# A hybrid attention block: head pairs across the key groups, scores in two 64-row tiles

## The diff under test

Heads h and h + 8 form a pair, one from each key group; the host reorders the columns of the query and gate weights, the rows of the branch weights, the bias and the sinks to match. The queries of both heads then stand in one tile of 128 rows, the first head in rows 0 to 63 and the second in rows 64 to 127, as the two key heads do. Each score matmul contracts over 64 rows, and the two heads alternate between the upper and the lower half of the array, each writing a PSUM bank of its own: odd blocks use the banks of the value products. The zero rows and their clearing go away, and the high and the low part of the queries are each one operation of 128 rows for a half, where they were two of 64 rows. A tile of unused space (spare) stands where the second half of the old query tiles was.

```diff
-PAIR_STEPS = 25
+PAIR_STEPS = 23
...
-        mem_nat = sb("mem_nat", [P, 2, D], F32, st)
         x_nat = sb("x_nat", [P, NBLK, D], F32, st)
+        mem_nat = sb("mem_nat", [P, 2, D], F32, st)
...
-        qz_hi = sb("qz_hi", [P, 2, S], F32R, st)
-        qz_lo = sb("qz_lo", [P, 2, S], F32R, st)
+        q_hi, q_lo = sb("q_hi", [P, S], F32R, st), sb("q_lo", [P, S], F32R, st)
         kT_hi, kT_lo = sb("kT_hi", [P, S], F32R, st), sb("kT_lo", [P, S], F32R, st)
+        spare = sb("spare", [P, 2 * S], F32, st)
...
             def scores(t, b):
...
-                for j in range(2):
-                    last = split_product(ps_s[:, b % 2, j * 2 * P + 2 * P - width:(j + 1) * 2 * P],
-                                         (qz_hi[:, j, q], qz_lo[:, j, q]),
-                                         (kT_hi[:, lo_key:lo_key + width], kT_lo[:, lo_key:lo_key + width]))
+                keys = slice(lo_key, lo_key + width)
+                cols = slice(2 * P - width, 2 * P)
+                if b == 1:
+                    pe.wait_ge(o_free, 2 + 4 * t)
+                for q_part, k_part in ((q_hi, kT_hi), (q_hi, kT_lo), (q_lo, kT_hi)):
+                    for j in range(KV_HEADS):
+                        rows = slice(64 * j, 64 * j + 64)
+                        last = mm((ps_s, ps_o)[b % 2][:, j, cols], q_part[rows, q], k_part[rows, keys],
+                                  start=(k_part is kT_hi and q_part is q_hi), stop=(q_part is q_lo))
                 last.then_inc(s_ready, 1)
...
             def values(t, b):
                 pe.wait_ge(t_evac, T_A + 8 * t + b + 1)
+                if b == 0:
+                    pe.wait_ge(s_free, S_A + 8 * t + NBLK)
...
-            def q_hi_part(half, w, g):
+            def q_hi_part(half, w):
                 wait_half(half, w, w)
-                for j in range(2):
-                    last = copy_hi(qz_hi[64 * g:64 * g + 64, j, half_cols(half)],
-                                   ps_proj[64 * j:64 * j + 64, half, :], HEAD_DIM ** -0.5)
-                last.then_inc(q_hi, 1)
+                copy_hi(q_hi[:, half_cols(half)], ps_proj[:, half, :], HEAD_DIM ** -0.5).then_inc(q_hi_s, 1)
...
-            for part in (qz_hi, qz_lo):
-                v.memset(f32(part[64:128, :, :]), 0.0).then_inc(q_cleared, 1)
...
-            def q_lo_part(half, g):
-                for jj in range(2):
-                    rows, src = slice(64 * g, 64 * g + 64), slice(64 * jj, 64 * jj + 64)
-                    last = rest(qz_lo[rows, jj, half_cols(half)], ps_proj[src, half, :],
-                                qz_hi[rows, jj, half_cols(half)], HEAD_DIM ** -0.5)
-                    if jj == 0:
-                        steps.tick(last)
-                last.then_inc(proj_free[half], 1)
+            def q_lo_part(half):
+                rest(q_lo[:, half_cols(half)], ps_proj[:, half, :], q_hi[:, half_cols(half)],
+                     HEAD_DIM ** -0.5).then_inc(proj_free[half], 1)
...
-                        last = v.tensor_tensor_reduce(prob[:, b, j, first:], ps_s[:, b % 2, j * 2 * P + first:(j + 1) * 2 * P],
+                        last = v.tensor_tensor_reduce(prob[:, b, j, first:], (ps_s, ps_o)[b % 2][:, j, first:2 * P],
...
-                            src = ps_o[64 * g:64 * g + 64, c % 2, :].rearrange("p (b h q) -> p b h q", b=2, h=2)[:, :, j, :]
+                            src = ps_o[64 * j:64 * j + 64, c % 2, :].rearrange("p (b h q) -> p b h q", b=2, h=2)[:, :, j, :]
...
-                    if 1 <= b <= 4 and g_next is not None and g_next != g:
-                        part, jj = (qz_hi, qz_lo)[b % 2], (b - 1) // 2
-                        v.memset(f32(part[0:64, jj, :]), 0.0).then_inc(q_cleared, 1)
...
+    heads = [h + j * PAIRS for h in range(PAIRS) for j in range(KV_HEADS)]
+    head_cols = np.concatenate([np.arange(h * HEAD_DIM, (h + 1) * HEAD_DIM) for h in heads])
+    in_cols = np.arange(inputs["w_in"].shape[2])
+    for tile in (COL_Q, COL_ZA):
+        in_cols[tile * P:(tile + KD) * P] = tile * P + head_cols
+    laid_out["w_in"] = np.asarray(inputs["w_in"])[:, :, in_cols]
+    laid_out["rel_bias"] = np.asarray(inputs["rel_bias"])[:, heads]
+    laid_out["sinks"] = np.asarray(inputs["sinks"])[:, heads]
+    w_branch[:, 0] = w_branch[:, 0][:, head_cols]
```

More of the change, by code:

```diff
@@ L162, in build @@
         unused_squares = sb("unused_squares", [P, D], F32, st)
+        x_nat = sb("x_nat", [P, NBLK, D], F32, st)
         mem_nat = sb("mem_nat", [P, 2, D], F32, st)
-        x_nat = sb("x_nat", [P, NBLK, D], F32, st)
         conv_nat = sb("conv_nat", [TAPS, D], F32, st)
@@ L234, in build @@
         scores_seen = sem("scores_seen")
-        q_hi, q_cleared = sem("q_hi"), sem("q_cleared")
+        q_hi_s = sem("q_hi_s")
         negmax_ready, exp_done = sem("negmax_ready"), sem("exp_done")
@@ L859, in _, with pair @@
                     nc.scalar.activation(th_a[:, half, :], ps_proj[:, half, :], ACT.Sigmoid).then_inc(proj_free[half], 1)
-            def q_hi_part(half, w, g):
+            def q_hi_part(half, w):
                 wait_half(half, w, w)
-                for j in range(2):
-                    last = copy_hi(qz_hi[64 * g:64 * g + 64, j, half_cols(half)],
-                                   ps_proj[64 * j:64 * j + 64, half, :], HEAD_DIM ** -0.5)
-                last.then_inc(q_hi, 1)
+                copy_hi(q_hi[:, half_cols(half)], ps_proj[:, half, :], HEAD_DIM ** -0.5).then_inc(q_hi_s, 1)
             hi_part(W_ZQ, 1, W_ZQ // 2)
-            act.wait_ge(q_cleared, 2)
             for half in range(2):
-                q_hi_part(half, W_Q0, 0)
+                q_hi_part(half, W_Q0)
             def qm_hi_part(i, half, w, full):
                 wait_half(half, w, full)
-                copy_hi(qm_hi[:, i, half_cols(half)], ps_proj[:, half, :], MEM ** -0.5).then_inc(q_hi, 1)
-            def pair(g_next, t):
+                copy_hi(qm_hi[:, i, half_cols(half)], ps_proj[:, half, :], MEM ** -0.5).then_inc(q_hi_s, 1)
+            def pair(last_pair, t):
                 w = W_ZQ + 2 * t
                 def next_q(half):
-                    if g_next is None:
+                    if last_pair:
                         qm_hi_part(0, half, w + 1, w + 1)
                     else:
-                        q_hi_part(half, w + 1, g_next)
+                        q_hi_part(half, w + 1)
                 def block_exp(b):
@@ L940, in pair @@
                     if b == 4:
-                        if g_next == 1 and isinstance(t, int):
-                            act.wait_ge(q_cleared, 6)
                         next_q(0)
                 next_q(1)
[L946 to L949, removed]
+            with act.Fori(0, PAIRS - 1) as t:
+                pair(False, t)
+            pair(True, PAIRS - 1)
             def mem_kv(w, n, t_use):
@@ L1222, in _ @@
                 last.then_inc(t_evac, 1)
-            dve.wait_ge(t_ready, 2 * KD + KD // 2)
-            for part in (qz_hi, qz_lo):
-                v.memset(f32(part[64:128, :, :]), 0.0).then_inc(q_cleared, 1)
             for c in range(2):
@@ L1249, in _, with pair @@
                 del todo[:part]
-            def q_lo_part(half, g):
-                for jj in range(2):
-                    rows, src = slice(64 * g, 64 * g + 64), slice(64 * jj, 64 * jj + 64)
-                    last = rest(qz_lo[rows, jj, half_cols(half)], ps_proj[src, half, :],
-                                qz_hi[rows, jj, half_cols(half)], HEAD_DIM ** -0.5)
-                    if jj == 0:
-                        steps.tick(last)
-                last.then_inc(proj_free[half], 1)
+            def q_lo_part(half):
+                rest(q_lo[:, half_cols(half)], ps_proj[:, half, :], q_hi[:, half_cols(half)],
+                     HEAD_DIM ** -0.5).then_inc(proj_free[half], 1)
             def qm_lo_part(i, half, n):
-                dve.wait_ge(q_hi, n + 1)
+                dve.wait_ge(q_hi_s, n + 1)
                 rest(qm_lo[:, i, half_cols(half)], ps_proj[:, half, :], qm_hi[:, i, half_cols(half)],
                      MEM ** -0.5).then_inc(proj_free[half], 1)
-            def pair(g, g_next, t, todo):
+            def pair(last_pair, t, todo):
                 w = W_ZQ + 2 * t
                 def next_q(half):
-                    if g_next is None:
+                    if last_pair:
                         qm_lo_part(0, half, 2 * PAIRS + half)
                     else:
-                        dve.wait_ge(q_hi, 2 * t + 3 + half)
-                        q_lo_part(half, g_next)
+                        dve.wait_ge(q_hi_s, 2 * t + 3 + half)
+                        q_lo_part(half)
                 def some(n):
@@ L1375, in pair @@
                         next_q(0)
-                    if 1 <= b <= 4 and g_next is not None and g_next != g:
-                        part, jj = (qz_hi, qz_lo)[b % 2], (b - 1) // 2
-                        v.memset(f32(part[0:64, jj, :]), 0.0).then_inc(q_cleared, 1)
-                    elif b in (6, 7, 8):
```

(17 more changed lines are left out.)

## The program it belongs to

```python
h = rms_norm(x, norm_g[l])
proj = jnp.einsum('bsd,de->bse', h, w_in[l])
q_a, k_a, v_a, z_a, u_c, z_c, q_m, z_m, g = jnp.split(proj, SPLIT_POINTS, axis=-1)
o_a = sliding_window_attention(q_a, k_a, v_a, sinks[l], rel_bias) * jax.nn.silu(z_a)
...
# sliding_window_attention, in blocks of 128 queries against 256 keys (own block and the one before)
s = jnp.einsum('bnqkgd,bnjkd->bnkgqj', qb, kb) * (HEAD_DIM ** -0.5)
s = jnp.where(mask, s + bias, -1e30)
p = jax.nn.softmax(jnp.concatenate([s, sink], axis=-1), axis=-1)[..., :-1]
o = jnp.einsum('bnkgqj,bnjkd->bnqkgd', p, vb)
```

## Where the time went without the edit

| what | value |
|---|---|
| time, median of 3 runs | 1623.19 us (1622.35 to 1624.15) |
| span of the profiled execution | 1620.3 us |
| PE busy | 1517.5 us (94%) |
| PE weight load busy | 1254.4 us (77%) |
| VectorE busy | 887.9 us (55%) |
| ScalarE busy | 527.4 us (33%) |
| chain of waits, by engine | PE 56%, VectorE 28%, issue 9%, ScalarE 4% |
| granted TensorE clock | 9 tenths or more in every slice |

### Its profile

One profiled execution on the slowest core, in us unless ns is written; L12 is line 12 of the kernel. 1 busy time (PEld: TensorE's weight loads), 2 busy tenths in 40 slices (PEclk: granted clock), 3 DMA queues, 4 the chain that ended last, 5 costly groups with the idle time before them and its releaser, 6 DMA issues.

```text
span 1620.3 us, 20663 instructions
## 1 busy us (share of the span) xinstructions
PE 1517.5 (94%) x7427; PEld 1254.4 (77%) x7427; DVE 887.9 (55%) x1319; ACT 527.4 (33%) x990; POOL 345.2 (21%) x150
## 2 busy tenths in 40 slices
PE   4999996999999989898989999999999999999897
PEld 3788885888778877777778778888788887888786
DVE  4379998777877778889896651000311113111532
ACT  5433332565455522332333442111311113111321
POOL 2122221111111131223231112212122212122410
PEclk9999998999999999999999999999999999999999
DMA  5311120111111121212121213111231113111232
GB/s 166 99 52 39 52 58 26 46 46 51 40 52 45 39 77 42 74 56 78 52 91 53 65 39 104 39 52 52 87 108 51 40 39 104 52 52 45 85 123 98
DMA packets 140998, 103.97 MB, mean 64 GB/s; under 512 B 3242, under 2 KB 132354, under 8 KB 140961
## 3 DMA queue, kind: packets, MB, share of 16 engines
q1 hardware_dynamic: 139520, 98.62, 19.8%
q0 software_dynamic: 1440, 4.87, 0.9%
HBM read 90.88 MB, written 14.70 MB: 65 GB/s over the span
## 4 chain that ended last, share of the span: by engine, by line
PE 56%; DVE 28%; issue 9%; ACT 4%; DMA 1%; DVEq 1%; SPq 0%; ACTq 0%; POOL 0%
PE ps_proj L459 29%; PE ps_proj L466 15%; DVE conv L1161 14%; DVE late_tiles L1161 4%; PE ps_t L487 2%; PE ps_s L440 1%; PE ps_s L442 1%; PE ps_s L441 1%; PE ps_o L440 1%; PE ps_o L442 1%; PE ps_o L441 1%; DVE qz_lo L1137 1%; ACT prob L893 1%; DVE oT_lo L1583 1%; DVE prob L1296 1%
## 5 line engine op out<-in xcount | busy, mean ns | idle before, releaser
L414 POOL TENSOR_TENSOR w_lo<-raw,w_hi 128x1024 fp32r<-128x1024 f32 x122 | 316.7, 2596 | 1175.5 <-ACT w_hi L768 1175.4
L459 PE MATMUL ps_proj<-hT_hi,w_hi 128*128 128x512 f32 x1312 | 520.6, 397 | 28.6 <-DVE qz_lo L1137 14.9
L459 PE MATMUL ps_proj<-hT_lo,w_hi 128*128 128x512 f32 x1312 | 520.1, 396 | 0.0
L466 PE MATMUL ps_proj<-hT_hi,w_lo 128*128 128x512 f32 x1312 | 341.5, 393 | 0.0
L459 PEld LDWEIGHTS ps_proj<-hT_hi,w_hi 128*128 128x128 f32 x1312 | 248.6, 190 | 81.2 <-issue 28.0
L459 PEld LDWEIGHTS ps_proj<-hT_lo,w_hi 128*128 128x128 f32 x1312 | 248.5, 189 | 46.0 <-issue 0.2
L1161 DVE SCALAR_TENSOR_TENSOR conv<-conv,taps 128x1024 f32<-128x1024 f32 x180 | 277.8, 1543 | 6.8 <-DVE late_tiles L1161 1.6
L466 PEld LDWEIGHTS ps_proj<-hT_hi,w_lo 128*128 128x128 f32 x1312 | 240.4, 188 | 45.7 <-issue 0.5
L768 ACT ACTIVATE w_hi<-raw 128x1024 fp32r<-128x1024 f32 x122 | 128.8, 1056 | 230.4 <-PE ps_proj L466 213.7
L1572 DVE TENSOR_TENSOR conv<-ps_proj,conv 128x512 f32<-128x512 f32 x32 | 22.2, 692 | 277.2 <-PE ps_proj L466 277.2
L459 PE MATMUL ps_proj<-oT_hi,w_hi 128*128 128x512 f32 x384 | 151.1, 393 | 3.8 <-DVE oT_lo L1583 3.8
(11 more groups left out here) (201 smaller groups left out, 1837.6 us busy)
## 6 DMA issues: line engine op xcount, KB each, us to landing
raw<-in_w_in SPq DMA_DIRECT2D x82, 512.0 KB, 3.8
raw<-in_w_branch SPq DMA_DIRECT2D x24, 512.0 KB, 3.4
raw<-in_w_mem_kv SPq DMA_DIRECT2D x16, 512.0 KB, 3.9
o_raw<-o_scratch SPq DMA_DIRECT2D x16, 512.0 KB, 5.9
x_nat<-in_x SPq DMA_DIRECT2D x8, 512.0 KB, 9.2
o_scratch<-sz_a SPq DMA_DIRECT2D x8, 512.0 KB, 3.1
o_scratch<-sz_m SPq DMA_DIRECT2D x4, 1024.0 KB, 4.1
raw<-in_w_out SPq DMA_DIRECT2D x8, 512.0 KB, 3.2
```

The costliest lines, as they stand in the source:

```text
L414: nc.gpsimd.tensor_tensor(w_lo[:, p, :, :].rearrange("p k n -> p (k n)"), raw[:, p, :], f32(w_hi[:, p, :, :]).rearrange("p k n -> p (k n)" ...
L459: mm(dst, w_hi[:, p, k, :], src[part][:, k, col], start=(k == 0 and part == 0), stop=False)
L466: last = mm(dst, w_lo[:, p, k, :], src[0][:, k, col], start=False, stop=(k == KD - 1))
```

## Timing with the edit

The kernel now needs 0.51% less time.

| kernel | time, median | ratio to before (95% interval) |
|---|---|---|
| before | 1623.45 us (4 runs, 1622.35 to 1624.15) | 1 |
| after | 1614.49 us (4 runs, 1612.76 to 1616.99) | 0.9949 (0.9936 to 0.9963) |

The kernel became 9.0 us faster, 0.5%. The profiled execution after has a span of 1612.8 us, against 1620.3 us before.

A forecast was written before the change was run, and what follows sets the result against it. It took the windowed attention's path to alternate between TensorE and VectorE with ScalarE. Evacuation 9, clearing 1 and scores 6 summed to 16 us, giving 1607 us, with 1597 to 1617 holding it 8 times in 10.

The forecast's parts named there:

- the evacuation: Query evacuation before each pair's scores: one 128-row operation instead of two, about 1.1 us a pair, 9 us in all.
- the row tiles: Score matmuls: halves side by side take 0.36 us, not 0.71; only each pair's first two blocks count, 6 us.
- the clearing: Clearing of the zero rows at the change of group: its removal gives perhaps 1 us more.
- The score stage was said to follow VectorE and ScalarE from the third block on: Scores: only the first two blocks shorten the path, 0.7 us a pair; the rest becomes TensorE waiting for probabilities.
- The prediction's hint that block 0 takes as long with half the columns: Block 0's six matmuls of 128 columns also take 0.72 us; perhaps the weight load, not columns, sets the pace.
- the case that the halves don't run side by side: Score matmuls: if the two row halves don't run side by side, 10 us of gain remain.
- The rival, slower at 1655 us: Switching whole-array and half-array weights exposes loads, 0.11 us for each of 384 matmuls, 42 us against 10; slower: chance 0.06.

## Looking back

### Why the prediction was right, and which term was too large

The kernel became 9.0 us faster (1623.45 to 1614.49 us, ratio 0.9949, 0.9936 to 0.9963). The main cause is the evacuation of the queries, not the row tiles: with both heads in one tile of 128 rows the low part of a half is one operation of 0.69 us where it was two of together 1.41 us, and this stands right before the first scores of each pair. TensorE had waited for it seven times, 4.1 us in all, and these waits are gone. With that evacuation alone put back into two operations the kernel took 1621.61 us (ratio 0.9982, 0.9973 to 0.9991), so that 5.4 of the 9 us were gone by the ratios. In the traces the first seven pairs of heads together took 6.5 us more (271.2 us in place of 264.7).

**The direction and the range** (1597 to 1617 us) held. The likeliest time, 1607 us, was 7.5 us too low: the sum said 16 us (9 for the evacuation, 6 for the row tiles, 1 for the clearing), the chip gave 9. The direction was right for the stated main reason; that the time lies inside the range owes to the range being wide enough for one term of 6 us to come out at about 1.

**The evacuation was said to bring 9 us over eight pairs, 1.1 us each.** Right in its mechanism and too large. It measured 6.5 us over the first seven pairs, 0.9 us each. In the seventh pair it was 0.83 us: 0.63 us in front of the first scores (0.95 us between the last projection matmul and them with two operations, 0.32 with one) and 0.2 us elsewhere. And there are seven handovers from pair to pair in the attention, not eight, since the last pair hands over to the memory branch, whose queries were one operation already.

**The score stage was said to follow VectorE and ScalarE from the third block on, so that most of a TensorE saving turns into waiting.** Right. Whole-array scores with one of the three products left out had some 15 us less matmul work and became 3.9 us faster by the ratios, with only 1.0 us of it in the first seven pairs of the traces; the waits for the first probabilities grew from 4.5 to 13.3 us. With the scores of two query blocks placed together, which frees some 1.7 us of TensorE a pair, the seventh pair stayed at 37.63 us.

**The step that failed is that two halves side by side halve the six score matmuls of a query block, 0.35 us for each of the first two blocks of a pair, 6 us in all.** The halves do run side by side, two matmuls in 0.12 us. But entering and leaving the half-array mode costs about 0.4 us a visit, which the sum put at nothing. At the border weight loads lose their overlap: a load that ran 0.23 us ahead of its matmul now starts with it. The trace shows this at each of the 64 entries; that it is the whole reason was not isolated. From the projection matmul before a block to the second one behind it, it is 1.22 us with the row tiles and was 1.17 us without. With the row tiles alone taken back (whole-array scores, the rest of the change kept) the kernel took 1617.87 us, ratio 0.9961, about 2 us more than with the change, with overlapping intervals; the first seven pairs took 1.2 us more in the traces. So the term of 6 us measured 1.2 us there. That this is not zero comes from where the price falls: part of it lies behind the block's last score, so that the second block reaches VectorE 2.66 us behind the first scores and not 2.99. With the scores of two blocks placed together the second block cost 0.33 us and both 1.55 us: the price is one of the visit, not of the block.

**The prediction's hint that block 0 takes as long with half the columns, so that something other than columns sets the pace,** named the weight load, perhaps, as the pace of every score matmul. In the half-array mode the loads of the two halves overlap as well (block 0's six matmuls took 0.49 us to the next projection and not 0.72); it is the border that costs. The 10 us that it kept for the case that the halves don't run side by side is near the 9 measured, but the halves do.

**The rival, slower at 1655 us because switching between whole-array and half-array weights leaves loads unhidden,** named what the trace shows and had the count wrong: it charged 384 matmuls with 0.11 us each, where only the borders of 64 visits pay, some 0.4 us each, and the overlap of the halves gives 0.35 us of that back.

**Removing the clearing was said to bring perhaps 1 us.** With the four clearing operations put back into the fourth pair, the fourth and fifth pair together took 78.42 us against 76.63: 1.8 us. TensorE waited 2.5 us in that pair for the low part of the probabilities before, 1.3 us with the clearing put back, and not at all after. This rests on one trace each; the time of that kernel (1614.10 us) doesn't show it.

The parts nearly add up: from the first scores of the first pair to those of the eighth it was 274.66 us (545.52 - 270.86) before and 264.65 us (536.03 - 271.38) after, 10.0 us less. Of these 6.5 are the evacuation, 1.2 the row tiles and 1.8 the clearing, 9.5 in all. The remaining 0.5 us was not traced to a part. Outside these pairs the profiled execution after is longer than that before, by 0.5 us ahead of the first scores and by 2.0 us behind those of the eighth pair, which leaves 7.5 us between the two spans. That last stretch is also 2.3 us longer in the kernel with the clearing put back than in the one after, whose code there is the same, so the 2.0 us are not put down to the change.

### What to carry to other kernels

Where half-array matmuls stand among whole-array ones, count what one visit saves (here 0.35 us for six matmuls of 256 columns) against what entering and leaving costs (here about 0.4 us) before you place them one block at a time. Ask first whether the stage's path runs through TensorE at all: here some 15 us less matmul work was worth 4 us at most. The cheap part of such a change can be the better one: a layout in which one operation covers 128 partitions in place of two of 64 halves an evacuation, and it counts almost in full where TensorE waits for it (0.63 us of 0.72).

### What the runs showed of the hardware that was not expected

- From whole-array to half-array matmuls the weight load doesn't run ahead: the load side stood idle for 0.36 us, and the load started with its matmul. About 0.1 us is lost at each of four starts: the first score matmul, the pair behind it, the first projection matmul after the block and the one behind that.
- The two halves of the array ran beside each other in both orders tried: with the three matmuls of the upper half ahead of the three of the lower in the program, the first and the fourth still start within 10 ns, and the block took 0.56 us from its first matmul to the projection, against 0.55.
- Within the mode the weight loads of the two halves overlap too: 64-row matmuls of 128 columns came at two in 0.11 to 0.12 us, where whole-array ones of that width took 0.11 us each.
